# A window softmax spread over three engines, and input scaling moved from GpSimd to VectorE

### What does this kernel compute?

```python
def reference(x, c, w_ada, ...):
    shift, scale, gate = jnp.split(silu(c) @ w_ada + b_ada, 3, axis=-1)
    h = rms_norm(x, g_pre) * (1 + scale) + shift          # x: (8, 2048, 1024)
    qa, ka, va, ga, qb, kb, vb, gb = jnp.split(h @ w_in, split_idx, axis=-1)
    qa, ka = axial_rope(rms_norm(qa)), axial_rope(rms_norm(ka))
    oa = global_attention(qa, ka, va) * silu(ga)          # A: 8 heads, 2 kv heads, all 2048 keys
    ob = window_attention(qb, kb, vb, rel_table, sink) * silu(gb)
    y = jnp.concatenate([oa, ob], axis=-1) @ w_out
    return x + gate * rms_norm(y, g_post)

def window_attention(...):                                # B: 8 heads, blocks of 128 queries, 384 keys
    s = q @ k / 8 + bias                                  # masked outside +-128 tokens
    m = max(max(s), sink)
    e = exp(s - m)
    p = e / (sum(e) + exp(sink - m))
    return p @ v
```

### Which lines change?

GpSimd takes max - score for each head of B, ScalarE exponentiates two heads in one operation without bias and sum, and VectorE sums two heads in one reduction, two steps later; the reciprocal comes one step later than before. GpSimd's normalisation is four scalar multiplications in place of one with a broadcast operand, and stands ahead of the shift of the fourth head of the half block that follows. In the rounds, the cast of v's weights and the scaling of the second group's x go from GpSimd to VectorE, and two of GpSimd's rope sums go ahead of its wait for the bias table. VectorE's scaling of a group's last round goes behind the first products of the next. One small gate job goes two steps later.

```diff
@@ pool_program @@
             pool_rope(e, 1)
-            e.wait_ge(d_wv, 16)
-            e.wait_ge(s_radd, 4)
-            e.tensor_copy(out=Wqkv[:, :, 640:896], in_=wv32).then_inc(s_wv, 1)
-            e.wait_ge(s_wv, 1)
-            pool_xn(e, 1, (0, 1, 2, 3), 1)
-            pool_rope(e, 2)
             e.wait_ge(s_xn, 8)
...
+            pool_rope(e, 2)
             pool_xn(e, 2, (0, 1, 2, 3), 2)
...
             pool_rope(e, 5)
+            pool_rope(e, 6)
+            pool_rope(e, 7)
             e.wait_ge(s_xn, 16)
             e.wait_ge(d_scr, 16)
             e.dma_start(out=BT, in_=bass.AP(scr_t, 127, [[511, 128], [65536, 8], [1, 384]])).then_inc(d_bt, 16)
-            for r in range(6, 12):
+            for r in range(8, 12):
                 pool_rope(e, r)
...
-            for n in range(NT):
-                for hb in range(2):
-                    pool_b_norm(e, n, hb)
...
+            for m in range(nM + 4):
+                q = (m - 7) // 4
+                if m >= 7 and m % 4 == 3:
+                    pool_b_norm(e, q // 2, q % 2)
+                if m < nM:
+                    pool_b_shift(e, m // 8, m % 8)
+                if m >= 7 and m % 4 == 3:
+                    pool_late_loads(e, q // 2, q % 2)
@@ pool_b_norm @@
-            e.tensor_tensor(out=P4[hb][:, :, jsl], in0=s4[hb][:, :, jsl], in1=den[:, i0:i0 + 4].unsqueeze(2).broadcast_to([128, 4, 128 * (c1 - c0)]),
-                            op=ALU.mult).then_inc(s_bn, 1)
+            for h in range(4):
+                e.tensor_scalar(out=P4[hb][:, h, jsl], in0=s4[hb][:, h, jsl], scalar1=den[:, i0 + h:i0 + h + 1], scalar2=1.0,
+                                op0=ALU.mult, op1=ALU.mult).then_inc(s_bn, 1)
+
+        def pool_b_shift(e, n, h):
+            c0, c1 = keys(n)
+            t = s4[h // 4][:, h % 4, 128 * c0:128 * c1]
+            e.wait_ge(s_ttr, 8 * n + h + 1)
+            e.tensor_scalar(out=t, in0=t, scalar1=-1.0, scalar2=nm[:, 8 * n + h:8 * n + h + 1], op0=ALU.mult, op1=ALU.add).then_inc(s_bsh, 1)
@@ act_program @@
-                if 1 <= m <= nM:
-                    act_b_exp(e, (m - 1) // 8, (m - 1) % 8)
+                if m >= 2 and m % 2 == 0:
+                    act_b_exp(e, (m - 2) // 2)
@@ act_b_exp @@
-            e.wait_ge(s_ttr, 8 * n + h + 1)
-            e.activation(out=t, in_=t, func=AF.Exp, scale=-1.0, bias=nm[:, 8 * n + h:8 * n + h + 1], accum_out=den[:, 8 * n + h:8 * n + h + 1]).then_inc(s_bex, 1)
-            if h % 4 == 3:
...
+            t = s4[j // 2][:, 2 * (j % 2):2 * (j % 2) + 2, 128 * c0:128 * c1]
+            e.wait_ge(s_bsh, 2 * p + 2)
+            e.activation(out=t, in_=t, func=AF.Exp).then_inc(s_bex, 1)
+            if j % 2 == 1:
@@ dve_program @@
             dve_rope_out(e, 0)
+            e.wait_ge(d_wv, 16)
+            e.tensor_copy(out=Wqkv[:, :, 640:896], in_=wv32).then_inc(s_wv, 1)
+            e.wait_ge(s_wv, 1)
+            e.wait_ge(s_rstd, 2)
+            for tb in range(4, 8):
+                e.tensor_scalar_mul(out=xn[tb], in0=xt[tb], scalar1=rstd1[:, tb:tb + 1]).then_inc(s_xn, 1)
...
                 if m < nM:
                     dve_b_scores(e, G, k8)
+                if m >= 4 and m % 2 == 0 and m < nM + 3:
+                    dve_b_sum(e, (m - 4) // 2)
...
-                if m >= 2 and m - 2 < nM and (m - 2) % 4 == 3:
-                    dve_b_den(e, (m - 2) // 8, ((m - 2) % 8) // 4)
+                if m >= 6 and m % 4 == 2 and m < nM + 3:
+                    dve_b_den(e, (m - 6) // 8, (m - 6) // 4 % 2)
@@ dve_b_sum (new) @@
+        def dve_b_sum(e, p):
+            n, j = p // 4, p % 4
+            c0, c1 = keys(n)
+            e.wait_ge(s_bex, p + 1)
+            e.tensor_reduce(out=den[:, 2 * p:2 * p + 2], in_=s4[j // 2][:, 2 * (j % 2):2 * (j % 2) + 2, 128 * c0:128 * c1], axis=AX.X, op=ALU.add).then_inc(s_bsm, 1)
```

More of the change, by code:

```diff
@@ L260, in build_program @@
         s_bden, s_br, s_bn, s_bpv, s_bo = sem("s_bden"), sem("s_br"), sem("s_bn"), sem("s_bpv"), sem("s_bo")
-        s_bp0 = sem("s_bp0")
+        s_bp0, s_bsh, s_bsm = sem("s_bp0"), sem("s_bsh"), sem("s_bsm")
         s_y, s_ysq, s_yln, s_yrstd, s_yt, s_yadd = sem("s_y"), sem("s_ysq"), sem("s_yln"), sem("s_yrstd"), sem("s_yt"), sem("s_yadd")
@@ L313, in build_program @@
             if G == 14:
-                work[m0].append(("g1", 1, 0, 0))
-                work[m0 + 1].append(("g2", 1, 0, 0))
+                work[m0 + 2].append(("g1", 1, 0, 0))
+                work[m0 + 3].append(("g2", 1, 0, 0))
             place(m0 + 4, ("ga", G // 4, G % 4))
@@ L362, in sp_program @@
                 for hb in range(2):
-                    e.wait_ge(s_bn, 2 * n + hb + 1)
+                    e.wait_ge(s_bn, 4 * (2 * n + hb) + 4)
                     if n == 0:
@@ new lines, in pool_late_loads @@
+        def pool_late_loads(e, n, hb):
+            if n >= 13 and n < 15:
+                for ch in (4 * (n - 13) + 2 * hb, 4 * (n - 13) + 2 * hb + 1):
+                    if ch == 4:
+                        e.wait_ge(s_g2, 2)
+                    e.dma_start(out=woslot[SLOT_WO[ch]], in_=wout_v[:, ch, :]).then_inc(d_wo[ch], 16)
+            if n == 4 and hb == 1:
+                e.wait_ge(s_f, number[("ga", 0, 3)] + 1)
+                e.dma_start(out=wslot[SLOT_GA[3]], in_=wcol_v[8]).then_inc(d_slot[SLOT_GA[3]], 16)
+            if n == 11 and hb == 1:
+                e.wait_ge(s_f, number[("qb", 3, 3)] + 1)
+                e.dma_start(out=wgate, in_=wada_v[4]).then_inc(d_wgate, 16)
+            if n == 12 and hb == 1:
+                e.wait_ge(s_f, number[("gb", 3, 3)] + 1)
+                e.wait_ge(s_g1, 1)
+                e.dma_start(out=wgate, in_=wada_v[5]).then_inc(d_wgate, 16)
@@ L468, in pool_xn @@
             e.wait_ge(s_rstd, nt + 1)
-            if nt == 1:
-                e.wait_ge(s_a1, 1)
             e.wait_ge(s_T, 4 * (nt - 1))
@@ L886, in act_tanh, with act_b_exp @@
             e.activation(out=etmp[g % 2], in_=xg[g % 2], func=AF.Tanh, scale=0.5).then_inc(s_tanh, 1)
-        def act_b_exp(e, n, h):
+        def act_b_exp(e, p):
+            n, j = p // 4, p % 4
             c0, c1 = keys(n)
-            jsl = slice(128 * c0, 128 * c1)
-            t = s4[h // 4][:, h % 4, jsl]
-            e.wait_ge(s_ttr, 8 * n + h + 1)
-            e.activation(out=t, in_=t, func=AF.Exp, scale=-1.0, bias=nm[:, 8 * n + h:8 * n + h + 1], accum_out=den[:, 8 * n + h:8 * n + h + 1]).then_inc(s_bex, 1)
-            if h % 4 == 3:
-                i0 = 8 * n + h - 3
-                e.wait_ge(s_bts, 2 * n + h // 4 + 1)
+            t = s4[j // 2][:, 2 * (j % 2):2 * (j % 2) + 2, 128 * c0:128 * c1]
+            e.wait_ge(s_bsh, 2 * p + 2)
+            e.activation(out=t, in_=t, func=AF.Exp).then_inc(s_bex, 1)
+            if j % 2 == 1:
+                i0 = 8 * n + 4 * (j // 2)
+                e.wait_ge(s_bts, p // 2 + 1)
                 e.activation(out=es[:, i0:i0 + 4], in_=es[:, i0:i0 + 4], func=AF.Exp).then_inc(s_bes, 1)
@@ L943, in dve_program @@
             dve_hT(e, 1, (2, 3))
-            dve_rope_out(e, 2)
             for nt in range(1, 4):
@@ L949, in dve_program @@
                     dve_hT(e, nt + 1, (0, 1))
+                dve_rope_out(e, r - 1)
                 dve_rope_t(e, r + 1, nt)
@@ L955, in dve_program @@
                 dve_rope_out(e, r + 1)
-                dve_rope_out(e, r + 2)
+            dve_rope_out(e, 11)
             e.wait_ge(s_rst, 12)
@@ L1057, in dve_rope_out @@
             e.wait_ge(s_rrq, r + 1)
-            if r == 2:
-                e.wait_ge(s_wv, 1)
             if r >= 4:
@@ L1121, in dve_b_scores @@
             if n >= 1 and h % 4 == 0:
-                e.wait_ge(s_bn, 2 * (n - 1) + hb + 1)
+                e.wait_ge(s_bn, 4 * (2 * (n - 1) + hb) + 4)
             e.tensor_tensor_reduce(out=s4[hb][:, h % 4, jsl], in0=bank(7)[:, 0:128 * (c1 - c0)], in1=BT[:, h, jsl], scale=-0.125,
@@ L1132, in dve_b_den @@
             k = 2 * n + hb
-            e.wait_ge(s_bex, 4 * k + 4)
+            e.wait_ge(s_bsm, 2 * k + 2)
             e.wait_ge(s_bes, k + 1)
```

### Where does the old version spend its time?

The page is one execution under the profiler, slowest core; times in us unless marked ns, Lnnn a source line. Parts: engine busy times, 40 slices in busy tenths (PEclk is TensorE's granted clock), DMA queues, the critical chain, the costliest instruction groups (busy, mean ns, idle before and its releaser), DMA issues.

```text
span 547.9 us, 12767 instructions; the slowest of 8 cores (542.2 to 547.9 us)
## 1 busy us (share of the span) xinstructions
PE 445.5 (81%) x4102; PEld 222.5 (41%) x4102; DVE 296.8 (54%) x660; ACT 413.8 (76%) x738; POOL 161.0 (29%) x108
## 2 busy tenths in 40 slices
PE   1047399788889898898898898898898979899994
PEld 0033165344334444444444444444444434444441
DVE  1346477774035645556546556546556544356876
ACT  1113956244599999999999999999999979953442
POOL 5002797457002222322422322322321423220000
PEclk9999789899889999999999999999999987799998
DMA  6999678442701121221231221131226565999983
GB/s 162 328 323 347 216 192 189 135 131 56 138 1 31 32 57 31 46 45 30 50 59 30 43 48 31 31 59 31 38 49 110 93 83 73 113 164 337 336 317 153
DMA packets 74291, 64.86 MB, mean 118 GB/s; under 512 B 54114, under 2 KB 65138, under 8 KB 73076
## 3 DMA queue, kind: packets, MB, share of 16 engines
q1 hardware_dynamic: 68788, 50.58, 34.2%
q0 software_dynamic: 5440, 13.47, 13.4%
HBM read 48.12 MB, written 10.50 MB: 107 GB/s over the span
## 4 chain that ended last, share of the span: by engine, by line
PE 36%; ACT 18%; DMA 16%; issue 16%; POOL 6%; DVE 5%; SPq 2%; ACTq 0%; DVEq 0%; POOLq 0%
ACT big L879 12%; PE psum L770 10%; PE psum L657 6%; DMA big<-big 6%; DMA big<-w_ada 6%; PE psum L672 5%; ACT big L893 5%; PE psum L716 5%; DMA scr<-row 4%; PE psum L639 2%; PE psum L603 2%; PE psum L744 2%; DVE big L1123 2%; POOL big L498 2%; POOL big L474 1%
## 5 line engine op out<-in xcount | busy, mean ns | idle before, releaser
L879 ACT ACTIVATE big<-psum 128x1024 bf16<-128x1024 f32 x256 | 267.8, 1182 | 7.5 <-PE psum L658 7.4
L498 POOL TENSOR_TENSOR big<-big 128x1536 bf16<-128x1536 f32 (+1 forms) x32 | 84.7, 2648 | 221.6 <-DVE big L1137 221.6
L1123 DVE CUSTOM_DVE_ANT_0 big<-psum,big 128x384 f32<-128x384 f32 (+1 forms) x128 | 76.7, 599 | 112.9 <-PE psum L744 112.1
L657 PE MATMUL psum<-big 64*128 64x512 bf16 x256 | 97.9, 391 | 37.3 <-ACT big L879 30.0
L658 PE MATMUL psum<-big 64*128 64x512 bf16 x256 | 100.0, 399 | 0.0
L893 ACT ACTIVATE big<-big 128x384 f32<-128x384 f32 (+1 forms) x128 | 98.8, 772 | 0.4 <-DVE big L1123 0.4
L716 PE MATMUL psum<-big 128*128 128x512 bf16 x352 | 92.9, 387 | 0.0
L672 PE MATMUL psum<-big 128*128 128x65 bf16 x2048 | 87.7, 196 | 0.3 <-ACT big L879 0.2
L672 PEld LDWEIGHTS psum<-big 128*128 128x128 bf16 x2048 | 72.1, 99 | 38.2 <-issue 37.9
L657 PEld LDWEIGHTS psum<-big 64*128 64x128 bf16 x256 | 23.0, 93 | 120.6 <-issue 120.0
L770 PE MATMUL psum<-big 128*128 128x512 bf16 x256 | 55.7, 379 | 0.4 <-issue 0.4
(11 more groups left out here) (113 smaller groups left out, 514.8 us busy)
## 6 DMA issues: line engine op xcount, KB each, us to landing
big<-x SPq DMA_DIRECT2D x28, 512.0 KB, 10.7
big<-w_ada SPq DMA_DIRECT2D x4, 2048.0 KB, 22.5
out<-big SPq DMA_DIRECT2D x15, 512.0 KB, 5.7
big<-w_col POOLq DMA_DIRECT2D x13, 256.0 KB, 8.6
big<-big SPq DMA_DIRECT2D x80, 32.0 KB, 3.8
big<-w_q SPq DMA_DIRECT2D x2, 1024.0 KB, 18.9
big<-x POOLq DMA_DIRECT2D x4, 512.0 KB, 7.5
scr<-row POOLq DMA_DIRECT2D x1, 2048.0 KB, 24.3
```

Of the source, the lines that this page charges most:

```text
L498: e.tensor_tensor(out=P4[hb][:, :, jsl], in0=s4[hb][:, :, jsl], in1=den[:, i0:i0 + 4].unsqueeze(2).broadcast_to([128, 4, 128 * (c1 - c0)]) ...
L657: e.matmul(bank(sL), QKA[lo, 4, ksl], QKA[lo, hp, qsl], start=True, stop=True)
L879: e.activation(out=PT[i % 4], in_=psum[:, sL:sL + 2, :], func=AF.Exp, scale=0.125).then_inc(s_exp, 1)
L1123: e.tensor_tensor_reduce(out=s4[hb][:, h % 4, jsl], in0=bank(7)[:, 0:128 * (c1 - c0)], in1=BT[:, h, jsl], scale=-0.125, scalar=nsink[:, h: ...
```

### How long did it take before?

| what | value |
|---|---|
| median of 3 runs | 550.53 us (548.82 to 553.61) |
| profiled execution | 549.82 us; span of its slowest core 547.9 us |
| busy in the span: TensorE, ScalarE, VectorE, GpSimd | 445.5, 413.8, 296.8, 161.0 us |
| busy from 240 to 320 us: TensorE, ScalarE, VectorE, GpSimd | 70.77, 80.00, 44.74, 21.14 us |
| busy from 60 to 80 us: TensorE, ScalarE, VectorE, GpSimd | 13.00, 13.13, 10.23, 19.40 us |
| VectorE copy of 128x512 from PSUM, mean (L1095) | 691 ns |

### What was expected?

ScalarE was taken to bound the attention stage, busy 80.0 of 80 us. Its 30 us saving less 27 us of waits gave 3 us, the rounds 4 us: 550.5 - 3 - 4, about 544 us, between 529 and 558.

### Faster or slower?

The kernel now needs 7.2% more time.

The changed kernel takes 593.12 us (median of 4 runs, 590.74 to 604.16) against 552.07 us for the kernel before in the same comparison; the ratio is 1.072, with a 95% interval of 1.064 to 1.081. One of the four executions, 604.16 us, fell into a slower state that some executions show whatever the kernel, and the ratio leaves it out. The profiled execution took 590.74 us; the span of its slowest core is 588.8 us.

What follows compares the result with a forecast made beforehand.

Steps and rivals of the forecast that it cites:

- ScalarE was the bound, and its B work gets shorter: Attention stage: ScalarE busy 80.0 of 80 us; four exponentials of 0.72 us replace eight of 0.60, saving 30 us.
- TensorE leaves room for most of it: Attention stage: TensorE, busy 70.8 of 80 us, lets most of ScalarE's 30 us saving through.
- ScalarE then waits perhaps 1 us or more twice in eight steps, some 27 us in all: Attention stage: shift on GpSimd, at times behind normalisation, delays ScalarE some 27 us, leaving a 3 us gain.
- The rounds: Rounds before attention: GpSimd loses a 1.89 us cast and four scalings, two rope sums stop waiting; gain 4 us.
- The way to the other side: Attention chain through VectorE and GpSimd costs 2.5 us or more per block beyond savings: 562 us; slower by over 1%: 0.23.

### Why was the prediction wrong?

The prediction was 544 us, between 529 and 558; the kernel takes 593.12 us against 552.07 us. The main cause is the shift (maximum minus score) that the change puts on GpSimd between VectorE's scores and ScalarE's exponential, made worse by the normalisation that stands in front of it in GpSimd's order. ScalarE waits 67.6 us for the shift. Without the shift, and with all else of the change, the kernel takes 536.94 us, 56 us less. A pair below is the exponential of two heads of B, which the change made one operation.

- **ScalarE was the bound, and its B work gets shorter: right.** Eight exponentials of one head, 0.60 us each with the accumulator read, became four of 0.75 us, which is 1.8 us in each of 16 blocks or 29 us; 30 us had been forecast. ScalarE's busy time fell from 413.8 to 392.0 us in all, and to 387.6 us with the shift left out.
- **"TensorE leaves room for most of it": right for most of the attention steps, not for their end.** With the shift left out, the attention steps took 326.3 us against 335.1 us before, so 9 of 29 us came through. In the twelve groups from the second to the thirteenth 14.0 of 21.6 us did; from 160 to 390 us ScalarE waited only 4.2 us for TensorE there. In the last three groups the steps took 7.7 us longer than before: over the run TensorE stood still for 14.7 us, against 3.6 us before, until the DMA that transposes B's probabilities had landed, and ScalarE waited behind it. The prediction had no term for that. In the changed kernel itself this wait is 1.4 us, so it is no part of the loss there.
- **"ScalarE then waits perhaps 1 us or more twice in eight steps, some 27 us in all": this is the step that failed, by its size.** The mechanism is the one that the trace shows, but ScalarE waits 67.6 us, not 27, and the attention steps, which were to gain 3 us, lose 48.3 us. (By its own terms, 1 us or more twice in each of 16 blocks, the sum was 32 us or more.) Before the 32 pairs that close a half block it waits 55.9 us, 1.75 us each. The normalisation takes 2.26 us and the shift 0.59 us, for which 2.0 and 0.5 had been put down; that is 0.35 us of it. The other part is when the normalisation can start, which the prediction didn't work out: the reciprocal comes late in VectorE's step, behind the sum, and with the sum cut to two keys these pairs waited 40.3 us. The other 32 pairs wait 11.6 us, 0.36 us each, where the prediction's sum had nothing: ScalarE comes to them before scores and shift of the second head are through.
- **The waits answer to what stands in the chain.** With the shift put ahead of the normalisation the kernel took 564.79 us and ScalarE's waits fell to 27.3 us, but VectorE's next scores then waited for the normalisation, 20.4 us in 160 us of the attention steps. With the normalisation on 16 keys in place of 384, in the change's order, it took 557.38 us. With VectorE's sum over two keys it took 570.26 us. So the order is worth 28 us, and each link in front of the shift counts; but only without the shift does the loss go as a whole. How what is left with a short normalisation, some 20 us, divides between the way through GpSimd and the four short operations stays open.
- **The rounds: right in kind, too low.** Moving v's cast and the second scaling to VectorE, and two rope sums ahead of the wait for the bias table, was put at 4 us. That part alone took the kernel from 550.28 to 542.25 us, 8.0 us. Which of the moves gave how much is open.
- **The way to the other side was named, and wrongly priced.** The prediction's slower case was this chain, with 2.5 us or more in each block beyond what ScalarE saves, at 562 us and a chance of 0.23 for any slowing by over 1%. Measured, it is (67.6 - 28.8) / 16 = 2.4 us in each block, close to that condition; but, as its words read, 16 times 2.5 us less 4 us for the rounds is 36 us, which makes about 587 us and not 562. In the numbers of the runs: the rounds alone give 8.0 us (550.28 to 542.25), the rest of the change without the shift 5.3 us more (to 536.94), and the shift on GpSimd costs 56 us.

Not the cause: VectorE's added sums by themselves, since with all of them and no shift the kernel took 536.94 us; nor the normalisation's new form, which takes 2.26 us where the old one took 2.75 us; nor TensorE's granted clock, which in the mean was a little lower on most cores. The span and mean granted clock of the quickest core of the kernel after and of the slowest one before:

```profile
core 1: 576.8 us, clock 0.966
```

```profile
core 3: 547.9 us, clock 0.962
```

At as high a clock the changed kernel is still 28.9 us longer. From 240 to 320 us the slowest core's clock was 0.96, against 1.00 (the upper level, 2.4 GHz) before and 1.00 without the shift. TensorE's idle time until A's exponentials were done had risen from 30.0 to 68.8 us over the run, and was 20.2 us without the shift. So the lower clock came and went with the waits.

### What carries over to other kernels?

An operation taken off the fullest engine and put on an idle one is paid twice if it lands between producer and consumer: by its own duration, and by whatever stands before it in the order of the engine that takes it. Before such a move, write down for one turn when the producer ends, when the new engine is free, and when the consumer wants the result; here, in the turn from 301 us on, 0.78 us lay between the start of the normalisation of 2.26 us and the end of the scores whose shift stood behind it, and the idle share of GpSimd (29% busy) said nothing of that. And when an engine that is busy for 80 of 80 us gets less to do, look at what comes next in each stage: with TensorE at 70.8 of 80 us, two thirds of the saving showed in the middle groups (14.0 of 21.6 us), while in the last three groups, where weights are loaded, waits for a DMA took part of it back.

### What did the runs show of the hardware?

- VectorE's gate product (two inputs in SBUF, 128x512) took twice as long when it met GpSimd's normalisation in its old form. In the kernel before, timeline of VectorE and of GpSimd:

```profile
311.54 0.69 DVE L1084 TENSOR_TENSOR big<-psum,big 128x512 bf16<-128x512 f32 x1 [0.47 <-PE psum L682]
312.15 1.37 DVE L1100 SCALAR_TENSOR_TENSOR big<-big 128x512 bf16<-128x512 f32 x1
...
316.44 0.69 DVE L1100 SCALAR_TENSOR_TENSOR big<-big 128x512 bf16<-128x512 f32 x1
```

```profile
310.22 2.75 POOL L498 TENSOR_TENSOR big<-big 128x1536 bf16<-128x1536 f32 x1 [7.12 <-DVE big L1137]
```

The first gate product ends at 313.52, 0.55 us after GpSimd's operation has ended at 312.97; the second met none and took 0.69 us. Seven of the 32 products began while the normalisation ran; they took 1.01 to 2.07 us, and each ended 0.54 or 0.55 us after it. The operation just ahead of the first one, with one input in PSUM, ran at the same time as the normalisation and took 0.69 us. In the kernel after, a product that begins during GpSimd's shift is held in the same way, but the shift is short: the longest product takes 0.79 us and ends 0.54 us after the shift. One that began 0.03 us after a shift had begun kept its 0.68 us, and that shift took 1.15 us.

```profile
163.11 0.79 DVE L1115 SCALAR_TENSOR_TENSOR big<-big 128x512 bf16<-128x512 f32 x1
```

```profile
162.78 0.58 POOL L508 TENSOR_SCALAR big<-big 128x384 f32<-128x384 f32 x1 [0.62 <-DVE big L1138]
```

The Trainium skill, "SBUF — State Buffer", section "Who interferes with whom", says that a VectorE instruction with two inputs in SBUF contends with a GpSimd instruction that reads SBUF; the trace agrees, with 1.37 us beside 0.69 us.

- The time of GpSimd's scalar multiplication doesn't fall in proportion to its elements: 0.57 us for 384 keys of each partition (2.26 us for four), 0.26 us for 16 (1.03 us for four).
